# Conformer convolution: four taps a chunk move from TensorE, two from VectorE, to ScalarE products that GpSimd adds up

## The edit

`SIDE_TAPS`, the taps on TensorE, goes from 14 to 10. ScalarE makes six more products a chunk (taps 12 to 17, into `parts`), after the two that it had. GpSimd adds the six up in three instructions (768, 256 and 256 elements a partition), with a new pair of semaphores toward ScalarE and VectorE. VectorE's running sums take 13 taps instead of 15, and one more add brings in GpSimd's sum.

```diff
--- before.py
+++ after.py
@@ -19,7 +19,7 @@
 TS = NSEQ * SL
 T = TP + TS
 RG_W, CF_W = 4, 31
-SIDE_TAPS = 14
+SIDE_TAPS, ADD_TAPS = 10, 6
 HEADS, KEYS, TOPK = 8, 128, 16
 GROUPS = 2 * HEADS
 PICKS = HEADS * TOPK
@@ -249,6 +249,7 @@
         conv_prod = view(work_f, E, NSEQ, SL, ZROW)
         diag = view(flat, CAND_SLOT * T, SIDE_TAPS, P)
         cv_side = view(work_f, C, 2, 2, TP)
+        parts = view(flat, 44 * T, 2, ADD_TAPS, TP)
 
 
         cand = [view(flat, CAND_SLOT * T, h, TOPK * TOPK) for h in (HEADS, HEADS, 2)]
@@ -316,6 +317,9 @@
         raw_read = sem("raw_read")
         prefix_ready = sem("prefix_ready")
         tap_first = sem("tap_first")
+        parts_ready = sem("parts_ready")
+        parts_added = sem("parts_added")
+        parts_summed = sem("parts_summed")
         gelu_ready = sem("gelu_ready")
         conv_done = sem("conv_done")
         block_done = sem("block_done")
@@ -442,6 +446,16 @@
                 for t in range(SL):
                     nc.gpsimd.tensor_copy(wide_w[:, :, t, t:t + CF_W], taps).then_inc(wide_ready, 1)
 
+            def add_parts(c):
+
+                pool.wait_ge(parts_ready, c + 1)
+                p = parts[:, c % 2, :, :]
+                nc.gpsimd.tensor_tensor(p[:, 0:3, :], p[:, 0:3, :], p[:, 3:6, :], ALU.add).then_inc(parts_added, 1)
+                for i in range(1, 3):
+                    pool.wait_ge(parts_added, 2 * c + i)
+                    nc.gpsimd.tensor_tensor(p[:, 0, :], p[:, 0, :], p[:, i, :], ALU.add).then_inc(
+                        parts_added if i == 1 else parts_summed, 1)
+
             for n in range(TOTAL):
                 if BY_POOL[n]:
                     k = n % SLOTS
@@ -450,6 +464,9 @@
                                             ALU.subtract).then_inc(lo_by_pool, 1)
                 if n == POOL_END - 1:
                     wide_weights()
+                if n == SLABS + LEAD - 1:
+                    for c in range(CH):
+                        add_parts(c)
 
 
         @block.scalar
@@ -477,6 +494,11 @@
                         ins = nc.scalar.activation(cv_side[:, c % 2, s, :], src, ACT.Identity, scale=w,
                                                    bias=col("cf_dw_b", c))
                 ins.then_inc(side_ready, 1)
+                for i in range(ADD_TAPS):
+                    k = SIDE_TAPS + 2 + i
+                    ins = nc.scalar.activation(parts[:, c % 2, i, :], z_ext[:, c, k:k + TP], ACT.Copy,
+                                               scale=col("cf_dw_w", k * CH + c))
+                ins.then_inc(parts_ready, 1)
 
             def split(n):
 
@@ -1196,7 +1218,7 @@
                     products = steps[0]
                     dve.wait_ge(side_ready, c + 1)
                     first, second = cv_side[:, c % 2, 0, :], cv_side[:, c % 2, 1, :]
-                    side = range(SIDE_TAPS + 2, SIDE_TAPS + 8)
+                    side = range(SIDE_TAPS + 2 + ADD_TAPS, SIDE_TAPS + 8 + ADD_TAPS)
                     for k in side:
                         dst = (first, second)[k % 2]
                         if k - side[0] >= 2:
@@ -1212,7 +1234,11 @@
                     k = side[-1] + 1
                     tap(c, k, cv[:, c, 0:TP], ps[:, NORM + c % 2, 0:TP]).then_inc(taps_read, 1)
                     did(V.tensor_tensor(first, first, second, ALU.add))
+                    joined = steps[0]
                     did(V.tensor_scalar(cv[:, c, TP:T], cv[:, c, TP:T], col("cf_dw_b", c), None, ALU.add))
+                    dve.wait_ge(step, joined)
+                    dve.wait_ge(parts_summed, c + 1)
+                    did(V.tensor_tensor(first, first, parts[:, c % 2, 0, :], ALU.add))
                     dve.wait_ge(taps_read, c + 1)
                     for k in range(k + 1, CF_W):
                         if k == CF_W - 2 and c + 2 < CH:
```

## What the kernel has to compute

```python
def conformer_mixer(xn, conv_buf, w_pw1, b_pw1, dw_w, dw_b, ln_g, ln_b, w_pw2, b_pw2):
    p = xn @ w_pw1 + b_pw1
    z = p[..., :D_CONV] * jax.nn.sigmoid(p[..., D_CONV:])
    z_ext = jnp.concatenate([conv_buf.astype(z.dtype), z], axis=1)
    c = causal_depthwise(z_ext, dw_w, dw_b)      # 31 taps, one weight a channel and tap
    c = jax.nn.silu(layernorm(c, ln_g, ln_b))
    y = c @ w_pw2 + b_pw2
    return y, z_ext[:, -(CONF_CONV_W - 1):]
```

## Baseline

| what | before |
|---|---|
| time, median of 3 runs | 2234.84 us (2232.92 to 2235.58) |
| profiled execution: its own time, its span | 2232.37 us, 2230.5 us |
| busy: PE, DVE, ACT, POOL | 2165.2, 1713.7, 1017.6, 84.6 us |
| DVE starts the sample product (L1194) of two chunks in a row | 1149.78 us, 1162.79 us |
| DVE starts the sample product of the last chunk | 1201.54 us |
| PE starts its last tap (L834) | 1196.6 us |
| PE taps (L834): matmuls in all, busy | 224, 49.5 us |
| ACT diagonals (L463): in all, busy, mean | 112, 33.8 us, 388 ns |

### Its profile

The page is one execution under the profiler, slowest core; times in us unless marked ns, Lnnn a source line. Parts: engine busy times, 40 slices in busy tenths (PEclk is TensorE's granted clock), DMA queues, the critical chain, the costliest instruction groups (busy, mean ns, idle before and its releaser), DMA issues.

```text
span 2230.5 us, 47256 instructions
## 1 busy us (share of the span) xinstructions
PE 2165.2 (97%) x19952; PEld 2128.4 (95%) x19952; DVE 1713.7 (77%) x3341; ACT 1017.6 (46%) x1485; POOL 84.6 (4%) x46
## 2 busy tenths in 40 slices
PE   7899999999999999999997999999999999999998
PEld 6899999999999999999996999999999999999998
DVE  6887986667877688865699679976678777788765
ACT  5653553334433344444655544533344433444453
POOL 1023000000000000000100050000000000000000
PEclk9999999999999999999998999999999999999999
DMA  5344544444444444445431434444444444444453
GB/s 169 114 145 133 170 153 143 143 143 154 153 153 148 143 147 148 142 161 188 133 90 49 137 133 151 163 151 143 143 152 152 153 151 143 146 145 146 152 163 114
DMA packets 99234, 320.99 MB, mean 144 GB/s; under 512 B 21328, under 2 KB 22480, under 8 KB 98768
## 3 DMA queue, kind: packets, MB, share of 16 engines
q1 hardware_dynamic: 98448, 315.79, 43.5%
q10 hardware_dynamic: 576, 2.18, 0.3%
HBM read 315.50 MB, written 2.43 MB: 143 GB/s over the span
## 4 chain that ended last, share of the span: by engine, by line
PE 81%; DVE 10%; DMA 4%; ACT 3%; issue 2%; POOL 0%; SPq 0%; DVEq 0%; ACTq 0%
PE ps L763 25%; PE ps L765 24%; PE ps L764 24%; PE ps L823 6%; DMA land<-stream_dram 4%; DVE w_lo L1301 2%; ACT w_hi L490 2%; DVE work L1186 1%; DVE hidden L1186 1%; POOL w_lo L449 0%; DVE work L1194 0%; DVE hidden L1206 0%; PE ps L878 0%; DVE act_lo L1012 0%; DVE rstd L1007 0%
## 5 line engine op out<-in xcount | busy, mean ns | idle before, releaser
L763 PE MATMUL ps<-act_hi,w_hi 128*128 128x288 f32 x2688 | 814.0, 303 | 33.8 <-DVE act_lo L1026 15.2
L1301 DVE TENSOR_TENSOR w_lo<-land,w_hi 128x1024 fp32r<-128x1024 f32 x560 | 684.0, 1221 | 162.6 <-ACT w_hi L490 156.6
L764 PE MATMUL ps<-act_hi,w_lo 128*128 128x288 f32 x2688 | 797.4, 297 | 0.0
L765 PE MATMUL ps<-act_lo,w_hi 128*128 128x288 f32 x2688 | 794.7, 296 | 0.0
L490 ACT CAST w_hi<-land 128x1024 fp32r<-128x1024 f32 x592 | 617.9, 1044 | 175.3 <-DMA land<-stream_dram 150.5
L763 PE MATMUL ps<-g_hi,w_hi 128*128 128x288 f32 x2048 | 610.8, 298 | 2.3 <-DVE g_lo L1528 1.8
L764 PE MATMUL ps<-g_hi,w_lo 128*128 128x288 f32 x2048 | 604.3, 295 | 0.0
L765 PE MATMUL ps<-g_lo,w_hi 128*128 128x288 f32 x2048 | 604.1, 295 | 0.0
L763 PEld LDWEIGHTS ps<-act_hi,w_hi 128*128 128x128 f32 x2688 | 508.2, 189 | 40.3 <-issue 33.4
L764 PEld LDWEIGHTS ps<-act_hi,w_lo 128*128 128x128 f32 x2688 | 509.2, 189 | 1.1
L765 PEld LDWEIGHTS ps<-act_lo,w_hi 128*128 128x128 f32 x2688 | 510.2, 190 | 0.0
(11 more groups left out here) (172 smaller groups left out, 974.6 us busy)
## 6 DMA issues: line engine op xcount, KB each, us to landing
land<-stream_dram SPq DMA_DIRECT2D x592, 512.0 KB, 3.3
x<-x_dram SPq DMA_DIRECT2D x2, 576.0 KB, 7.9
y_t_dram<-hidden SPq DMA_DIRECT2D x8, 144.0 KB, 1.9
work<-keys_dram SPq DMA_DIRECT2D x1, 1024.0 KB, 8.0
work<-keys_dram ACTq DMA_DIRECT2D x1, 1024.0 KB, 7.4
work<-cstate_dram ACTq DMA_DIRECT2D x1, 960.0 KB, 10.5
cfs_t_dram<-hidden SPq DMA_DIRECT2D x8, 120.0 KB, 6.1
work<-blocks_dram SPq DMA_DIRECT2D x4, 128.0 KB, 5.0
```

The lines of the kernel that those rows point to most:

```text
L763: nc.tensor.matmul(out, w_hi[:, slot, wsl], hi, start=start, stop=False)
L764: nc.tensor.matmul(out, w_lo[:, slot, wsl], hi, start=False, stop=False)
L765: return nc.tensor.matmul(out, w_hi[:, slot, wsl], lo, start=False, stop=stop)
L1301: V.tensor_tensor(w_lo[:, k, :], land[:, n % LANDS, :], w_hi[:, k, :].bitcast(F32), ALU.subtract).then_inc(lo_by_dve, 1)
```

## Timing with the edit

New time over old: 1.0072, so slower.

| what | before | after |
|---|---|---|
| time, median of 4 runs | 2234.27 us (2232.92 to 2235.58) | 2249.77 us (2246.9 to 2252.2) |
| ratio, after to before | | 1.0072, 95% interval 1.006 to 1.0084 |
| profiled execution: its own time, its span | 2232.37, 2230.5 us | 2248.51, 2246.7 us |
| busy: DVE, ACT, POOL | 1713.7, 1017.6, 84.6 us | 1729.8, 1027.1, 116.4 us |
| DVE from the sample product of chunk 1 to that of chunk 2 | 13.0 us | 15.09 us |

The kernel got slower by about 15.5 us. Lines have moved: VectorE's taps are L1208 (L1186 before), its sample product and reduction L1216 and L1228 (L1194 and L1206), its splits L1327 (L1301), GpSimd's adds L453 and L456.

The account below looks back on a forecast made before the run. VectorE's stream was taken to bound the convolution stage. Eight chunks, each losing 2.94 us to GpSimd's adds and saving 0.36 us, less 1.2 us once, gave 19.4 us slower: 2254 us, range 2244 to 2262 us.

Parts of the forecast that it names:

- What bounds the stage: Conformer's convolution, eight chunks of 13.0 us: VectorE's own stream sets the end; TensorE, run ahead, only gains slack.
- The main cause: In each convolution chunk, every GpSimd add stops the VectorE taps it meets, which have two operands in SBUF.
- The size of a stop: GpSimd's adds in each of eight chunks: 768 + 256 + 256 elements, by rate 2.94 us a chunk, lost to VectorE.
- little of it would fall beside instructions with one operand: GpSimd's adds come up while VectorE's first six taps of a chunk run, so little falls on one-operand instructions.
- The savings: VectorE, each chunk: two taps less, 0.39 us apart, and one more add, at most 0.42 us: 0.36 us less.
- The start 1.2 us earlier: Ahead of the first chunk: ScalarE writes four diagonals fewer before the cast and split VectorE awaits, 4 x 0.30 us, once.

## Afterwards

### Why the prediction was right, and where its sum was off

**What bounds the stage: right.** VectorE was taken to set the end although TensorE was as full as it, since TensorE had run ahead. Four taps a chunk less on TensorE brought no time of their own: after the change TensorE stands at 11.19 us busy in a window of 15 us, while VectorE is at 14.93 us.

**The main cause: right.** The prediction said that each GpSimd add would stop the VectorE taps that it meets, from one VectorE instruction on 128x8 values that had taken 2.22 us beside a GpSimd add of 2.35 us. That is what happens. The six taps on the running sums take 5.04 us instead of 2.46 us. With GpSimd's adds left out (and five of the six products out of the sum) and all else of the change kept, they are back at 2.46 us, and the kernel is at 0.999 of the time before (interval 0.9981 to 1.0). With nothing but the six ScalarE products and the adds put into the old kernel they take 5.00 us, and the kernel is 1.0089 times as long (1.0072 to 1.0106). And where the running sums lie in PSUM, so that a tap has one operand in SBUF instead of two, the taps take 2.44 us beside the adds. The adds are 20.1 us of VectorE's time in this stage; the change saves 5.2 us in it; together the stage grew by 14.6 us and the kernel by 15.5 us.

**The size of a stop: too large.** The prediction took the 1,280 elements of a chunk at GpSimd's rate, 2.94 us, and all of it as lost in each of eight chunks, 23.5 us. In the stage the runs show about 20 us: 20.1 us with the products and adds put into the old kernel, 19.8 us between the stage of the changed kernel with the adds and without. In each of the first six chunks the six taps lose 2.53 to 2.59 us. Three of the six lose it, one to each add. In one chunk the starts of the first two taps lie 2.01 us apart beside the add of 768 elements, and the next ones 0.88 and 0.89 us beside the adds of 256, where 0.40 us is usual: 1.61, 0.48 and 0.49 us lost, where the rate gave 1.76, 0.59 and 0.59 us. A short add begins 0.13 us before the tap that it stops.

The last two chunks don't follow the pattern: together they lose 4.4 us, where 5.9 us had been forecast. ScalarE has no further gate to wait for there, so the adds of the last chunk run in the second last, partly beside the reduction, which isn't stopped; the taps of the second last chunk take 3.39 us and those of the last 2.46 us. What is lost beside them falls on other VectorE instructions, above all a gate of 128x32 values (1.80 us instead of 0.25 us) and a split of a weight slab (2.53 us instead of 1.21 us).

So the step at fault is that all of the adds' time, by rate, was taken as lost in every chunk. That little of it would fall beside instructions with one operand held in the first six chunks, where none of it did, and only in part in the second last.

**The savings: a little too small.** Two taps less and one add more were to give 0.36 us a chunk; without GpSimd's adds a chunk is 12.50 us instead of 13.01, so 0.51 us. In part that is because the new add was counted with its length of 0.42 us, while the next start follows 0.34 us after its own. The start 1.2 us earlier came as forecast: from the split of the fifth slab to the first sample product VectorE took 7.24 us before and 6.07 us after, as ScalarE writes ten diagonals there instead of fourteen. Both errors of size go the same way: the stage grew by 14.6 us where 19.4 us had been forecast, and the time came out at 2249.8 us where 2254 had been named.

The Trainium skill describes the mechanism in the page "SBUF — State Buffer", section "Who interferes with whom": a VectorE instruction with two inputs in SBUF contends with a GpSimd instruction that reads SBUF, as its second input comes through a read interface that the two share, under an exclusive lock, and the order of issue decides which of them is blocked. The runs agree: 5.0 us with two inputs in SBUF, 2.44 us with one, and the first add itself waiting out the sample product, 2.41 us instead of 1.82 us. The same section of the Trainium skill says of the reduction that it never contends on this chip; it took 1.28 us before and 1.27 us beside an add that began inside it.

### What to carry to other kernels

Work that goes to GpSimd is not off VectorE's path when it reads SBUF while VectorE reads two operands from SBUF: here 3.5 us of adds a chunk cost VectorE about 2.55 us, and two taps less, with one add more, gave back 0.51 us. Before moving work there, look in the profile for a place where the two engines already meet, and see whether the VectorE instruction ends with the GpSimd one; one such row was enough to forecast the direction of this result, and a cost of the adds that was a fifth too large. If GpSimd must work beside a full VectorE, the running sum of VectorE can lie in PSUM (six taps beside the adds: 2.44 us instead of 5.0 us). That was tried in two of the eight chunks, and the kernel was still slower than before (2240.44 against 2231.8 us, one run each); no run shows the whole kernel that way.

### What the runs showed of the hardware

A VectorE instruction with one tensor operand was stopped as well, in the second last chunk of each of the three kernels that have the adds. VectorE's timeline of that chunk after the change:

```profile
1202.86 1.27 DVE L1228 TENSOR_REDUCE hidden<-work 128x32 f32<-128x1088 f32 x1
1204.06 2.53 DVE L1327 TENSOR_TENSOR w_lo<-land,w_hi 128x1024 fp32r<-128x1024 f32 x1
1206.52 0.47 DVE L1208 SCALAR_TENSOR_TENSOR hidden<-hidden,cols,ps 128x256 f32<-128x256 f32 x1
1206.91 0.55 DVE L1236 TENSOR_TENSOR work<-work 128x256 f32<-128x256 f32 x1
1207.38 0.70 DVE L1238 TENSOR_SCALAR hidden<-hidden,cols 128x32 f32<-128x32 f32 x1
```

and GpSimd's of the same stretch:

```profile
1203.70 1.81 POOL L453 TENSOR_TENSOR hidden<-hidden 128x768 f32<-128x768 f32 x1 [2.63 <-ACT hidden L499]
1205.59 2.45 POOL L456 TENSOR_TENSOR hidden<-hidden 128x256 f32<-128x256 f32 x2
```

The reduction keeps its 1.27 us beside the first add, and the split, with two operands in SBUF, takes 2.53 us where it takes 1.21 us otherwise. The tap that reads PSUM takes its 0.47 us in the middle of the adds. The add of a column to 128x32 values (L1238) takes 0.70 us here, as in the two experiments with the adds, and 0.23 us in the other chunks; it ends at 1208.08 us, with GpSimd's last add (1208.04 us). It has one tensor in SBUF, so two tensor operands in SBUF are not the only case. The Trainium skill, in the page "SBUF — State Buffer", section "Who interferes with whom", has such one-operand instructions contend with GpSimd when they run in a mode that uses both pairs of ports; no run here shows in which mode this one ran.
